# Expert tokens gathered in rows of 16 with a tenth weight slot, shift-mixed low-rank inputs, and a re-ordered projection stage in a one-core decoder layer

**Profiler page.** One profiled execution on the slowest core, in us unless ns is written; L12 is line 12 of the kernel. 1 busy time (PEld: TensorE's weight loads), 2 busy tenths in 40 slices (PEclk: granted clock), 3 DMA queues, 4 the chain that ended last, 5 costly groups with the idle time before them and its releaser, 6 DMA issues.

```text
span 824.3 us, 16038 instructions
## 1 busy us (share of the span) xinstructions
PE 619.4 (75%) x7356; PEld 476.1 (58%) x7356; DVE 255.3 (31%) x455; ACT 173.5 (21%) x292; POOL 37.8 (5%) x53
## 2 busy tenths in 40 slices
PE   1798987899989987999989656567475665664745
PEld 1787986787879887977656334344243333432423
DVE  3714865784325747243241101001010010010101
ACT  3235642533225333341100000000000000000000
POOL 4400000000000000000000000000000000000000
PEclk9999999999989999989999888978888888888887
DMA  9504522020005946669989999999999999999993
GB/s 290 190 1 159 202 103 103 2 105 2 4 2 174 423 169 206 246 272 393 421 359 427 427 423 427 421 428 422 425 426 424 426 425 423 427 423 425 427 422 112
DMA packets 38656, 238.72 MB, mean 290 GB/s; under 512 B 5468, under 2 KB 7724, under 8 KB 22204
## 3 DMA queue, kind: packets, MB, share of 16 engines
q1 hardware_dynamic: 33000, 233.62, 69.3%
q10 hardware_dynamic: 4996, 2.90, 1.2%
q0 software_dynamic: 592, 1.16, 0.5%
HBM read 236.61 MB, written 1.06 MB: 288 GB/s over the span
## 4 chain that ended last, share of the span: by engine, by line
PE 46%; DMA 34%; issue 7%; DVE 7%; ACT 5%; ACTq 1%; SPq 0%; DVEq 0%
DMA ring<-in_w_gate_dram 25%; PE bank L1327 15%; PE bank L1791 9%; DMA slab<-in_w_gate_dram 6%; PE bank L1783 3%; DMA ring<-in_w_in_dram 2%; PE bank L1817 2%; DVE wl L289 2%; ACT wh L284 1%; PE bank L1545 1%; PE bank L1560 1%; PE bank L1758 1%; PE bank L1559 1%; PE bank L1826 1%; PE bank L1354 1%
## 5 line engine op out<-in xcount | busy, mean ns | idle before, releaser
L1791 PE MATMUL bank<-ring,reg 128*32 128x256 f32 x1408 | 106.7, 470 | 86.6 <-issue 86.1
L1327 PE MATMUL bank<-xs,wh 128*128 128x256 f32 x768 | 148.7, 296 | 18.7 <-DVE wl L289 15.8
L1327 PEld LDWEIGHTS bank<-xs,wh 128*128 128x128 f32 x768 | 126.1, 201 | 22.6 <-DVE wl L289 16.9
L1791 PEld LDWEIGHTS bank<-ring,reg 128*32 128x32 f32 x1408 | 61.0, 134 | 130.6 <-issue 117.2
L1327 PE MATMUL bank<-xs,wl 128*128 128x256 f32 x384 | 111.9, 291 | 0.0
L1213 DVE TENSOR_TENSOR slab<-bank,reg 64x256 f32<-64x256 f32 x32 | 13.7, 427 | 276.9 <-ACT reg L737 276.9
L289 DVE TENSOR_TENSOR wl<-ring,wh 128x2048 fp32r<-128x2048 f32 x28 | 68.5, 2458 | 75.1 <-ACT wh L284 74.9
L1791 PE MATMUL bank<-slab,reg 128*32 128x256 f32 x640 | 53.7, 507 | 42.7 <-issue 42.7
L737 ACT ACTIVATE reg<-bank 64x256 f32<-64x256 f32 x32 | 12.0, 375 | 349.9 <-PE bank L1791 349.9
L1327 PEld LDWEIGHTS bank<-xs,wl 128*128 128x128 f32 x384 | 77.2, 201 | 0.0
L1791 PEld LDWEIGHTS bank<-slab,reg 128*32 128x32 f32 x640 | 31.3, 144 | 64.7 <-issue 59.5
(11 more groups left out here) (311 smaller groups left out, 722.9 us busy)
## 6 DMA issues: line engine op xcount, KB each, us to landing
ring<-in_w_gate_dram SPq DMA_DIRECT2D x22, 2048.0 KB, 33.9
ring<-in_w_up_dram SPq DMA_DIRECT2D x22, 2048.0 KB, 38.4
ring<-in_w_down_dram SPq DMA_DIRECT2D x22, 2048.0 KB, 39.6
ring<-in_w_in_dram SPq DMA_DIRECT2D x10, 2048.0 KB, 7.7
slab<-in_w_gate_dram SPq DMA_DIRECT2D x10, 2048.0 KB, 32.9
slab<-in_w_up_dram SPq DMA_DIRECT2D x10, 2048.0 KB, 37.4
slab<-in_w_down_dram SPq DMA_DIRECT2D x10, 2048.0 KB, 38.6
ring<-in_w_out_dram SPq DMA_DIRECT2D x2, 2048.0 KB, 9.6
```

Source lines behind the costliest of these rows:

```text
L1327: ins = pe.matmul(bank_ap, stat[a], mov[b], start=(first and i == 0 and fresh), stop=(last and i == 2), skip_group_check=True)
L1791: ins = pe.matmul(gu_bank[b][32 * j:32 * j + 32, 0:256], xt[k], w[:, k, 256 * (j % 2):256 * (j % 2) + 256], start=(k == 0), stop=(k == KD ...
```

**Old kernel.**

| | us |
|---|---|
| median of 3 runs | 827.69 (823.82 to 828.33) |
| the profiled execution's own time | 826.4 |
| its span in the trace | 824.3 |
| TensorE matmuls busy | 619.4 (75%) |
| VectorE busy | 255.3 (31%) |
| ScalarE busy | 173.5 (21%) |
| GpSimd busy | 37.8 (5%) |

**Task.**

```python
xn = rms_norm(x, norm_mix_g)
r_p, k_p, v_p, q_m, k_m, v_m, gate_r, gate_m = jnp.split(xn @ w_in, SPLITS, axis=-1)
xx = token_shift(xn) - xn
xw, xa, xg = xn + xx * mu_x[0], xn + xx * mu_x[1], xn + xx * mu_x[2]
w = -softplus(-(w0 + tanh(xw @ w1) @ w2)) - 0.5
a = sigmoid(a0 + (xa @ a1) @ a2)
g = sigmoid(xg @ g1) @ g2
y_r = groupnorm(rwkv7_scan(...)) * g           # plus a bonus term
y_m = moba_branch(q_m, k_m, v_m, ...)
h = sigmoid(gate_r) * (y_r @ w_br_rwkv) + sigmoid(gate_m) * (y_m @ w_br_moba)
x = x + h @ w_out
t = rms_norm(x, norm_ffn_g)
# comb: two gates a token, from w_grp and w_exp
hid = silu(einsum('td,edh->teh', t, w_gate)) * einsum('td,edh->teh', t, w_up)   # 32 experts, 512 hidden
x = x + einsum('teh,ehd->td', hid * comb[..., None], w_down)
```

**Modification.**

- The selected inputs are kept for 16 experts instead of 32 (`xTe` is half as wide). `dispatch(2)` is gone; in steps 8 to 23 each step makes one k-slice for eight experts (`refill`) in the spare gate/up bank, after its down product, and ScalarE copies it over the inputs of experts already done.
- The memory so freed becomes a tenth weight slot. Loads are asked for by slot, ten apart; the fourth chunk is asked for at half 24, earlier than the others were.
- The low-rank inputs: instead of splitting the weights into two parts on GpSimd and making products with the token and the shifted token, VectorE mixes the three inputs, and TensorE makes one product each, the two 64-wide ones in the two halves of the columns.
- ScalarE splits halves three ahead, after the evacuation. Branch inputs `ysp` are split into memory of their own, the attention one right after its heads.
- The router's small loads are issued on GpSimd's queue rather than on ScalarE's. The first two halves of w_out are done in order of the inputs' parts. The query and key norms, the first `gram` products and `turn` are re-ordered.

```diff
-NR = 9
-ORDER = (2, 3, 4, 5, 0, 1, 6, 8, 7)
+NR = 10
+ORDER = (2, 3, 4, 9, 5, 0, 1, 6, 8, 7)
 FAR = 4096.0
+XG = 8
+XW = 2 * XG * S
...
-        WL, WM = A(3 * CHUNK, KD, 256), A(3 * CHUNK + 2048, KD, 256)
+        WL = A(3 * CHUNK, KD, 256)
+        xd_ = A(0, KD, T)
+        XM = [A(2048 * (i + 1), KD, T) for i in range(3)]
...
-        ysp = xs[:, :].rearrange("p (b q c t) -> p b q c t", b=2, q=2, c=CT)
-        hTm = R(O_AR, KD, T)
+        ysp = nc.alloc_sbuf_tensor_at("ysp", [P, CHUNK], F32R, offset=reg_at + 4 * O_XNT)[:, :].rearrange("p (b q c t) -> p b q c t", b=2, q=2, c=CT)
+        hTm = R(O_YR, KD, T)
...
+        SUM_BANK, SPREAD_BANK = (0, 0, 1), (4, 4, 0)
...
-        xTe = [R(O_XNT + 1024 * k if k < 6 else O_YR + 1024 * (k - 6), NE * S) for k in range(KD)]
+        xTe = [R((O_B, O_YR)[k // 4] + XW * (k % 4), XW) for k in range(KD)]
...
+        xp = [xTe[k][:, XW // 2:XW].rearrange("p (a t) -> p a t", a=TT) for k in range(KD)]
...
         def slot_of(idx):
             r = ORDER[idx % NR]
+            if r == NS + 3:
+                return R(O_XNT, CHUNK)
...
         CHUNKS = ((0, 4), (4, 16), (16, 32))
+
+        def refill(e):
+
+            c, k = (e - XG) // KD, (e - XG) % KD
+            return c, k, slice(S * (2 * XG + XG * c), S * (3 * XG + XG * c)), slice(S * XG * c, S * XG * (c + 1))
+
+        def refilled(e):
+            return min(max(e - XG, 0), 2 * KD)
...
             sp.wait_ge(s["y"], 1)
+            def load(idx):
+                moe_load(idx, idx // 3, idx % 3)
+
             for idx in range(3):
-                moe_load(idx, 0, idx)
+                load(idx)
             for c in range(11, PRE):
                 pre_load(c)
-
+            sp.wait_ge(s["half"], 24)
+            load(3)
             sp.wait_ge(s["hm"], 8)
-            moe_load(3, 1, 0)
+            load(4)
             freed(PRE - 2)
-            moe_load(4, 1, 1)
+            load(5)
             freed(PRE - 1)
-            moe_load(5, 1, 2)
+            load(6)
             sp.wait_ge(s["half"], 2 * PRE)
-            for q in range(3):
-                moe_load(6 + q, 2, q)
-            for e in range(3, NE):
-                sp.wait_ge(s["gu"], e - 2)
-                moe_load(3 * e, e, 0)
-                moe_load(3 * e + 1, e, 1)
-                sp.wait_ge(s["dn"], e - 2)
-                moe_load(3 * e + 2, e, 2)
+            for idx in range(7, NR):
+                load(idx)
+            for idx in range(NR, 3 * NE):
+                last = idx - NR
+                sp.wait_ge(s["gu" if last % 3 < 2 else "dn"], last // 3 + 1)
+                load(idx)
...
-            pool.wait_ge(s["lora_w"], 48)
-            pool.wait_ge(s["PT"], 1)
-            for i, (lo, hi) in enumerate(((0, 64), (64, 128), (128, 256))):
-                mu = VT[:, V_MX + KD * i:V_MX + KD * (i + 1)]
-                link(pool.tensor_tensor(WM[:, :, lo:hi], WL[:, :, lo:hi], bcast(mu, 2, hi - lo), ALU.mult))
-            pool.tensor_tensor(WL, WL, WM, ALU.subtract).then_inc(s["musplit"], 1)
+
+            pool.wait_ge(s["ylo"], 2)
+            for j in range(4):
+                pool.dma_start(Wr[:, 2 * j:2 * j + 2, 0:NG], w_grp[0, 256 * j:256 * j + 256].rearrange("(p q) n -> p q n", q=2))\
+                    .then_inc(s["wr"], 16)
+                pool.dma_start(Wr[:, 2 * j:2 * j + 2, NG:NG + NE], w_exp[0, 256 * j:256 * j + 256].rearrange("(p q) n -> p q n", q=2))\
+                    .then_inc(s["wr"], 16)
+            pool.dma_start(gcol, norm_ffn_g[0].rearrange("(j p q) -> p j q", j=4, q=2)).then_inc(s["wr"], 16)
+            pool.dma_start(gff, norm_ffn_g[0].rearrange("(p k) -> p k", k=KD)).then_inc(s["wr"], 16)
+            pool.dma_start(brc[:, 0:NG], bcast(b_grp[0], 0, P)).then_inc(s["wr"], 16)
+            pool.dma_start(brc[:, NG:NG + NE], bcast(b_exp[0], 0, P)).then_inc(s["wr"], 16)
...
-            pre_hi(act, 0)
-            pre_hi(act, 1)
+            for g in range(NB):
+                pre_hi(act, g)
...
             for g in range(12):
-                if g >= 1:
-                    pre_hi(act, g + 1)
                 evac(g)
+                pre_hi(act, g + NB)
                 if g == 1:
                     lora_hidden()
...
+                elif g in (9, 10):
+                    root(g - 9)
...
-                if L in LEVEL_LO:
-                    pre_hi(act, LEVEL_LO[L])
...
+            def y_hi(b, src):
+                act.activation(ysp[:, 1 - b, 0], src, ACT.Copy).then_inc(s["ysplit"], 1)
+
+            act.wait_ge(s["avc"], H)
+            y_hi(1, ym)
...
+            act.wait_ge(s["yr"], 1)
+            y_hi(0, yr)
...
-            y_hi(1, ym)
             pre_hi(act, 22)
-            act.wait_ge(s["yr"], 1)
-            y_hi(0, yr)
...
-            for j in range(4):
-                act.dma_start(Wr[:, 2 * j:2 * j + 2, 0:NG], w_grp[0, 256 * j:256 * j + 256].rearrange("(p q) n -> p q n", q=2))\
-                   .then_inc(s["wr"], 16)
-                act.dma_start(Wr[:, 2 * j:2 * j + 2, NG:NG + NE], w_exp[0, 256 * j:256 * j + 256].rearrange("(p q) n -> p q n", q=2))\
-                   .then_inc(s["wr"], 16)
-            act.dma_start(gcol, norm_ffn_g[0].rearrange("(j p q) -> p j q", j=4, q=2)).then_inc(s["wr"], 16)
-            act.dma_start(gff, norm_ffn_g[0].rearrange("(p k) -> p k", k=KD)).then_inc(s["wr"], 16)
-            act.dma_start(brc[:, 0:NG], bcast(b_grp[0], 0, P)).then_inc(s["wr"], 16)
-            act.dma_start(brc[:, NG:NG + NE], bcast(b_exp[0], 0, P)).then_inc(s["wr"], 16)
             for n, (lo, hi) in ((6, (0, 4)), (7, (4, 6)), (8, (6, 8))):
+                if n == 6:
+                    pre_hi(act, 25)
                 act.wait_ge(s["hm"], n)
...
+            for n in range(KD, 2 * KD, 2):
                 take(n)
...
+                if XG <= e < 3 * XG:
+                    c, k, _, cols = refill(e)
+                    act.wait_ge(s["xd"], 2 * KD + refilled(e + 1))
+                    act.activation(xTe[k][:, cols], gu_bank[1 - e % 2][:, 0:S * XG], ACT.Copy,
+                                   scale=gff[:, k:k + 1]).then_inc(s["xe_a"], 1)
...
+            dve.wait_ge(s["xnT"], KD)
+            link(dve.tensor_tensor(xd_, xnT[:, :, 0:T], xnT[:, :, 1:T + 1], ALU.subtract))
+            for i in range(3):
+                for k in range(KD):
+                    ins = dve.scalar_tensor_tensor(out=XM[i][:, k, :], in0=xd_[:, k, :],
+                                                   scalar=VT[:, V_MX + KD * i + k:V_MX + KD * i + k + 1],
+                                                   in1=xnT[:, k, 1:T + 1], op0=ALU.mult, op1=ALU.add)
+                ins.then_inc(s["xmix"], 1)
...
+            dve.wait_ge(s["lora"], 1)
             shift_mix(0, 1, kk)
...
+            qk_root(1)
             pre_lo(dve, 12)
...
-            qk_root(1)
             qk_norm(1, kb, VT[:, V_KG:V_KG + 1])
...
+            dve.wait_ge(s["ysplit"], 1)
+            dve.tensor_tensor(ysp[:, 0, 1], ym, ysp[:, 0, 0].bitcast(F32), ALU.subtract).then_inc(s["ylo"], 1)
             pre_lo(dve, 15)
...
             link(dve.reciprocal(Bc, Bc))
+            pre_lo(dve, 18)
             link(dve.tensor_tensor(yr, yr, Bc, ALU.mult))
...
-            for g in range(18, 22):
-                pre_lo(dve, g)
-            dve.wait_ge(s["ysplit"], 1)
-            dve.tensor_tensor(ysp[:, 1, 1], ym, ysp[:, 1, 0].bitcast(F32), ALU.subtract).then_inc(s["ylo"], 1)
+            pre_lo(dve, 19)
+            pre_lo(dve, 20)
             dve.wait_ge(s["ysplit"], 2)
-            dve.tensor_tensor(ysp[:, 0, 1], yr, ysp[:, 0, 0].bitcast(F32), ALU.subtract).then_inc(s["ylo"], 1)
+            dve.tensor_tensor(ysp[:, 1, 1], yr, ysp[:, 1, 0].bitcast(F32), ALU.subtract).then_inc(s["ylo"], 1)
+            pre_lo(dve, 21)
...
+            dve.wait_ge(s["ylo"], 2)
             mix(20)
             pre_lo(dve, 22)
             mix(21)
             pre_lo(dve, 23)
+            pre_lo(dve, 24)
             mix(22)
-            pre_lo(dve, 24)
+            pre_lo(dve, 25)
+
             def h_lo(n, lo, hi):
                 dve.wait_ge(s["hhi"], n)
                 dve.tensor_tensor(hl[:, lo:hi], hTm[:, lo:hi], hh[:, lo:hi].bitcast(F32), ALU.subtract).then_inc(s["hlo"], 1)
-            dve.wait_ge(s["half"], 24)
             h_lo(1, 0, 4)
             mix(23)
             h_lo(2, 4, 6)
             h_lo(3, 6, 8)
-            pre_lo(dve, 25)
...
                 ins.then_inc(s["half"], 1)
             def lora_in():
-                pe.wait_ge(s["musplit"], 1)
-                for a in range(2):
-                    for k in range(KD):
-                        pe.matmul(banks[2][:, T * a:T * a + T], WL[:, k, P * a:P * a + P], xnT[:, k, 1:T + 1],
-                                  start=(k == 0), stop=False)
-                        ins = pe.matmul(banks[2][:, T * a:T * a + T], WM[:, k, P * a:P * a + P], xnT[:, k, 0:T],
-                                        start=False, stop=(k == KD - 1))
+                pe.wait_ge(s["lora_w"], 48)
```

(136 more changed lines are left out.)

19 lines of the change are left out of this document (2 added, 17 removed).

**After the run.** Run time went down by 5.0%.

The changed kernel takes 785.01 us (median, 783.74 to 785.61) against 828.01 us (823.82 to 829.13) for the kernel before, run beside it: a ratio of 0.9503 with a 95% interval of 0.9469 to 0.9538, 43.0 us faster. The forecast was 803 us with a range of 795 to 814; the direction was right, the size was short by 18 us. (The profiled executions span 783.7 us after and 824.3 us before.)

What follows compares the result with a forecast made beforehand. The expert-weight stream at 425 GB/s was taken to bound the kernel from about 380 us, with TensorE nearly full before 371 us. Gains of 4.9 + 3.6 + 16 (projection stage) = 24.5 us gave 803 us, range 795 to 814.

Steps and rivals of the forecast that it cites:

- Where the kernel is bound: From about 380 us, the 425 GB/s expert-weight stream; end is first slot release, about 371 us, plus chunks, holes and tail.
- Expert stage: Tenth slot takes one chunk in the 360 to 370 us hole, 4.9 us; hole at 410 to 420 us closes, 3.6.
- The rival to the forecast: Expert stage: refills and copies delay every freed slot by 1.7 us, costing 27 us, 830 us; held unlikely, slower 0.03.
- The 30 us of slack: Expert stage: weight slots have about 30 us of slack, so refills delaying every freed slot was held unlikely.
- Re-ordered small products: Projection stage: re-ordered norms and the idle around the low-rank stage give perhaps 3 us, an estimate.
- Branch and output inputs: Projection stage: the branch and output inputs take away some 5 of 7.8 us of waits.
- Splits three ahead: Projection stage: takes away the 3.8 us of waits for split weights after the first one.
- Low-rank inputs: Projection stage: 24 products instead of 32, 16 side by side, halve 13.3 us, gaining 6.6; VectorE's mixing may return 2.

**Why the forecast had the direction and missed the size.**

**Main cause.** The kernel became 43.0 us faster (828.0 to 785.0) mostly because TensorE waits less, and runs less at the low clock, between the pieces of the projection stage, ahead of the stage that the stream of expert weights bounds. The first slots for expert weights come free 33.0 us sooner (at 338.1 instead of 371.1 us), and behind that point the weight stream of 425 GB/s sets the time in both kernels. Up to the end of the low-rank products nothing is gained (1.2 us longer: the products are 6.6 us shorter, and an added wait and the low clock behind it take that back). Behind them 34.2 us are gained, by the windows 22.7 of idle time of TensorE that is gone and 11.2 of granted clock that came back. The largest single part is the order of the small products around the attention: with that alone put back the changed kernel takes 803.1 us, 18.1 more. The branch and output-projection stage put back costs 10.1 us, ScalarE's order of splits 5.0, the tenth slot 4.0, the low-rank inputs nothing.

**Where the kernel is bound: right.** The forecast said that the end is the first release of slots plus the remaining chunks plus holes. In the traces of the three variants that moved the release, the end follows within 2 us: a release 9.8 us later gave an end 7.9 us later, 19.4 gave 19.1, 6.9 gave 5.0. The forecast also called TensorE nearly full ahead of the release; it stood idle 53.6 of 371.1 us there, and most of the gain came out of that idle time.

**Expert stage, 4.9 us for the tenth slot and 3.6 for a closed hole in the stream, 8.5 us: right.** From the release to the end it became 7.6 us shorter. With the tenth slot taken away it is 3.3 us longer by the traces (the whole kernel 4.0 by the medians). The other 4.3 us come with nine slots too, so they go with the closed hole: it ran at 274 GB/s before and is at 432 GB/s now (426 with nine slots), and the dispatch that stood in front of it fell from 24.4 to 10.6 us. The rival to the forecast, refills that hold up each freed slot and cost 27 us, did not come about: the stream runs at 425 GB/s from 430 to 660 us, the stretch that holds all sixteen refills. (The 30 us of slack by which the forecast held it unlikely stood in no row.) They took 21.3 us of TensorE, 1.3 each where 0.9 had been reckoned, in a stage where it has idle time.

**Re-ordered small products, 3 us: the step that failed.** The forecast gave the re-ordered norms, together with the idle time around the low-rank stage, "perhaps 3 us". Between the low-rank stage and half 12 I took the waits of one line only, that of the big products for their split weights (3.8 us). The wait table of the kernel before, read between 60 and 240 us, has 3.1 + 3.1 + 2.6 + 2.3 + 2.2 + 1.6 = 14.9 us on five other lines, all of them small products that the change moves or that stand next to moved ones; 1.6 of these are left on the answering lines. With the waits went the clock behind them. With only the order put back the kernel takes 803.1 us, 18.1 more where 3 had been forecast; in the stretch from half 2 to half 12 that is 12.9 us of idle time and 5.2 of lower clock. Some 3 us of it are an interplay: with splits three ahead, ScalarE's split of half 11 comes before the copies that the old order waits for, and that wait is 4.0 us where it was 2.2.

**Branch and output inputs, 5 us: the mechanism right, the size halved.** With this stage put back the kernel takes 795.1 us, 10.1 more. The two waits that the forecast took its 5 us from did fall by that much (7.8 to 2.8 us); a wait of 1.9 us for split weights in the same stretch went too and was in no term, and the clock behind the waits is some 2.7 us more.

**Splits three ahead, 3.8 us: about right.** With ScalarE's old order of splits the kernel takes 790.0 us, 5.0 more, and the release comes 6.9 us later; the waits for split weights are 4.1 us again. My later theory, that this part carried most of the surprise, asked for 9 to 14 us and fell.

**Low-rank inputs, 6.6 us less 2: wrong.** The products became 6.6 us shorter as forecast (13.6 to 7.0 us; the forecast's 13.3 reads the starts a little short), yet with the old inputs put back the kernel takes 783.6 us, no more than the changed one. VectorE's mixing, 9.6 us in one piece, stands in front of constants that TensorE needs next, and TensorE waits 5.8 us for them, where the forecast charged 2 us; the half behind that wait took 6.75 us instead of 5.95. The forecast charged the new VectorE work by a guess instead of asking which product queues behind it.

**The clock, left out of the sum.** In the kernel before, half 5 comes after 2.5 us of idleness of TensorE, and takes 7.5 us at a granted clock of 0.77; with 20 products of no use in that wait it takes 6.0 us at 1.00, and the same holds for half 9 (7.0 to 6.0 us). The two levels are 1.2 and 2.4 GHz, and in these rows the fall follows a wait. So a wait of 2.5 us cost 4.0 there. It is no rule for every wait: one of 3.1 us in the same kernel left the clock at 1.00. The Trainium skill, page "TensorE: Matmul & The Clock Gate", section "What's actually happening", has the clock set by how busy the engine has lately been; the filled waits agree with that, 7.5 us against 6.0.

**The parts do not add up to the whole.** The five parts put back one at a time sum to 18.1 + 10.1 + 5.0 + 4.0 - 1.5 = 35.7 us of the 43.0 by the medians, and to 38.6 by the ratios to the kernel before in their own sessions. The shorter dispatch is in none of them and adds 4.3 by the traces; some 3 us stand in both the orders' and the splits' share. So 3 to 6 us stay unexplained.

**What to carry to other kernels.**

Where one engine is nearly full ahead of the point that sets the end, add up all rows of its wait table in that stretch, not those of the line with the most busy time: the small products between the big ones held 15 us here. Where the clock row of the stretch behind a wait of TensorE is under 1.00, price the wait at more than its length. And when work moves to an idle engine, look at what the full engine needs next from that engine: 6.6 us of saved products were lost to 9.6 us of VectorE work put in front of a small constant.

**What the hardware showed that I had not expected.**

The granted clock fell after waits as short as 2.2 to 2.5 us and cost 1.0 to 1.5 us in the half that followed (7.0 and 7.5 us instead of 6.0), while a wait of 3.1 us in the same kernel left it at 1.00. Filling the two short waits with products that nobody reads kept it at 1.00, with no less moved by DMA beside them.

Two 64-wide products in the two halves of the array's columns do run side by side: 16 products with 128 x 64 weights (32 records) took 3.7 us, as long as 8 with 128 x 128 weights (16 records). The Trainium skill, page "TensorEngine Tiling (Array Packing)", section "Theoretical Speedup", gives up to twice the speed for 64 columns, and the two rows agree, 3.7 us each.
